# Softmax maxima as four extra contraction rows instead of a product of ones with a diagonal

### Which function is being tuned?

```python
GQA_HEADS, GQA_KV_HEADS, GQA_HEAD_DIM = 8, 2, 64
MLA_HEADS, MLA_NOPE_DIM, MLA_ROPE_DIM, MLA_V_DIM = 4, 64, 32, 64   # SEQ = 512, DEPTH = 2

def gqa one_block(qi):
    s = jnp.einsum('bkgqd,bskd->bkgqs', qi, k) * scale
    p = jax.nn.softmax(s, axis=-1)
    return jnp.einsum('bkgqs,bskd->bkgqd', p, v)

def mla one_block(args):
    s = (jnp.einsum('bhqd,bshd->bhqs', qn_i, k_nope) + jnp.einsum('bhqr,bsr->bhqs', qr_i, k_pe)) * scale
    p = jax.nn.softmax(s, axis=-1)
    return jnp.einsum('bhqs,bshd->bhqd', p, v)
```

### What was edited?

The row maxima no longer enter through a product of their own. TensorE multiplies nm (as the weights, 4 columns) with the identity, which turns the maxima into 4 rows of 128 in PSUM (`turn_maxima`). VectorE multiplies these rows with a 4x4 piece of the identity (`max_row`), which gives 4 rows of 512 in which row c holds the maxima of query chunk c and zeros elsewhere. They are written behind the 64 rows of a copy of the queries (`q3`, made by GpSimd in `q_again`), or behind the 96 rows of `mqf`, and the keys get four rows of ones behind theirs. The last product of each score tile then runs over 68 or 100 rows and adds the maxima. The product with `diag` and the operation that makes `diag` are gone, and the low part of the keys is written to one half of the partitions only.

```diff
-                def shift(h):
-                    pool.wait_ge(S["nmax"], lay * N_TILES + (h + 1) * TC)
+                def q_again(h):
+                    pool.wait_ge(S["q2hi"], lay * GH + h + 1)
                     if h >= 2:
                         pool.wait_ge(S["s_tile"], lay * N_TILES + (h - 1) * TC)
-                    nc.gpsimd.tensor_tensor(diag[:, h % 2, :].rearrange("p (c n) -> p c n", c=TC),
-                                            ident[:].unsqueeze(1).to_broadcast([P, TC, P]),
-                                            nm[:, h % 2, :].unsqueeze(2).to_broadcast([P, TC, P]),
-                                            ALU.mult).then_inc(S["shift"], 1)
+                    nc.gpsimd.tensor_copy(q3[0:GD, h % 2, :], qf[(h % 2) * GD:(h % 2 + 1) * GD, h // 2, :]
+                                          ).then_inc(S["q3"], 1)
+                    pool.wait_ge(S["q3"], lay * GH + h + 1)
...
+        ROW = lambda h: slice(GD, GD + TC) if h < GH else slice(MD, MD + TC)
...
+                def turn_maxima(h):
+                    pe.wait_ge(S["nmax"], lay * N_TILES + (h + 1) * TC)
+                    mm(ps[ROW(h), N_BANK(h, TC - 1), 0:P], nm[:, h % 2, :], ident[:], start=True, stop=True).then_inc(S["nm_tr"], 1)
...
                     if h < GH:
                         mm(ps[:, bank, :], ka[:, h // 4, keys], Q2[h % 3], start=True, stop=False)
-                        mm(ps[:, bank, :], kb[:, h // 4, keys], Q2[h % 3], start=False, stop=False)
+                    if sc == 0:
+                        if h < GH:
+                            pe.wait_ge(S["q3"], lay * GH + h + 1)
+                        elif h == GH:
+                            pe.wait_ge(S["m_one"], lay + 1)
+                        pe.wait_ge(S["nm_row"], lay * HEADS + h + 1)
+                    if h < GH:
+                        ins = mm(ps[:, bank, :], kb[row, h // 4, keys], q3[row, h % 2, :], start=False, stop=True)
                     else:
-                        mm(ps[:, bank, :], mkf[0:MD, h - GH, keys], mqf[0:MD, h - GH, :], start=True, stop=False)
-                    if sc == 0:
-                        pe.wait_ge(S["shift"], lay * HEADS + h + 1)
-                    mm(ps[:, bank, :], ones_r[:], diag[:, h % 2, :], start=False, stop=True).then_inc(S["s_tile"], 1)
+                        ins = mm(ps[:, bank, :], mkf[row, h - GH, keys], mqf[row, h - GH, :], start=True, stop=True)
+                    ins.then_inc(S["s_tile"], 1)
...
                         peaks(h + 1, [3])
                     scores(h, 3)
+                    if after:
+                        turn_maxima(h + 1)
                     if whole:
                         values(p, [2, 3])
...
+                def max_row(h):
+                    rows = ROW(h)
+                    dst = q3[rows, h % 2, :] if h < GH else mqf[rows, h - GH, :]
+                    if h == 0:
+                        dve.wait_ge(S["q3"], lay * GH + 1)
+                    dve.wait_ge(S["nm_tr"], lay * HEADS + h + 1)
+                    tt(dst.rearrange("p (c n) -> p c n", c=TC),
+                       ps[rows, N_BANK(h, TC - 1), 0:P].unsqueeze(1).to_broadcast([TC, TC, P]),
+                       ident[rows, rows].unsqueeze(2).to_broadcast([TC, TC, P]), ALU.mult).then_inc(S["nm_row"], 1)
...
                 for h in range(HEADS):
                     if h and h + 1 < HEADS:
                         maxima(h + 1)
+                    if h in (1, 2):
+                        max_row(h + 1)
                     if h in B7_FIRST and B7[B7_FIRST[h]][0] in ("pe", "v"):
                         bank7(B7_FIRST[h])
                     if h >= 4 and h % 2 == 0:
                         pair_out((h - 4) // 2)
+                        if h + 1 < HEADS:
+                            max_row(h + 1)
                     if h:
                         row_sums(h - 1)
+                    if h >= 3 and h % 2 and h + 1 < HEADS:
+                        max_row(h + 1)
```

More of the change, by code:

```diff
@@ L255, in build @@
             krs = sb("krs", [P, T], F32, s)
-            diag = sb("diag", [P, 2, T], F32R, s)
+            q3 = sb("q3", [P, 2, T], F32R, s)
             q2c = sb("q2c", [P, T], F32R, s)
@@ L289, in build @@
                 "ha_mm", "hu_copy", "he_mm", "ho_mm", "he_copy", "h_prod", "hc_mm", "h_done",
-                "q2hi", "q2lo", "m_hi", "n_tile", "nmax", "shift", "s_tile", "p_ready", "summed", "pv", "den_mm", "den_inv",
+                "q2hi", "q2lo", "q3", "m_hi", "m_one", "n_tile", "nmax", "nm_tr", "nm_row", "s_tile", "p_ready", "summed", "pv", "den_mm", "den_inv",
                 "y_pair", "q_roped",
@@ L575, in _ @@
                 pool.wait_ge(S["q2lo"], lay * GH + 2)
-                lo(lay * ITEMS + I_OUT, 0)
-                shift(0)
-                pool.wait_ge(S["shift"], lay * HEADS + 1)
+                q_again(0)
+                q_again(1)
                 q_lo(2)
                 pool.wait_ge(S["q2lo"], lay * GH + 3)
[L581 to L584, removed]
+                lo(lay * ITEMS + I_OUT, 0)
+                pool.wait_ge(S["lo_ready"], split(lay, I_OUT) + 2)
+                for h in range(2, GH):
+                    q_again(h)
+                    if h + 1 < GH:
                         q_lo(h + 1)
                         pool.wait_ge(S["q2lo"], lay * GH + h + 2)
-                    if h == GH - 1:
-                        lo(lay * ITEMS + I_OUT + 1, 1)
+                    if h == 3:
+                        nc.gpsimd.memset(mkf[MD:MD + TC, :, :], 1.0).then_inc(S["m_one"], 1)
+                        pool.wait_ge(S["m_one"], lay + 1)
+                lo(lay * ITEMS + I_OUT + 1, 1)
                 for n in range(I_OUT + 2, I_UP + 1, 2):
@@ L1193, in gate @@
                             peaks(0, [k])
+                        if t == WIN - 1 and k == DC - 1:
+                            turn_maxima(0)
                     tiles(lay, t, t % 2, W_BANK[t], DC, gh, gl, 0, True, True, cols, gate)
@@ L1313, in scores @@
                         pe.wait_ge(S["nstd"], lay * 7 + 6)
-                        pe.wait_ge(S["klo"], lay * 4 + 4)
+                        pe.wait_ge(S["klo"], lay * 3 + 3)
                     elif i == 1:
@@ L1319, in scores @@
                     keys = slice(sc * P, (sc + 1) * P)
+                    row = slice(0, ROW(h).stop)
                     if h < GH:
                         mm(ps[:, bank, :], ka[:, h // 4, keys], Q2[h % 3], start=True, stop=False)
-                        mm(ps[:, bank, :], kb[:, h // 4, keys], Q2[h % 3], start=False, stop=False)
-                    else:
-                        mm(ps[:, bank, :], mkf[0:MD, h - GH, keys], mqf[0:MD, h - GH, :], start=True, stop=False)
-                    if sc == 0:
-                        pe.wait_ge(S["shift"], lay * HEADS + h + 1)
-                    mm(ps[:, bank, :], ones_r[:], diag[:, h % 2, :], start=False, stop=True).then_inc(S["s_tile"], 1)
+                    if sc == 0:
[6 more added lines that the diff above has]
+                        ins = mm(ps[:, bank, :], kb[row, h // 4, keys], q3[row, h % 2, :], start=False, stop=True)
+                    else:
+                        ins = mm(ps[:, bank, :], mkf[row, h - GH, keys], mqf[row, h - GH, :], start=True, stop=True)
+                    ins.then_inc(S["s_tile"], 1)
                 if lay == 0:
@@ L1797, in klo @@
                         rows = slice(kv * GD, (kv + 1) * GD)
[L1798 to L1801, removed]
+                        dve.wait_ge(S["khi"], lay * 4 + 2 * kv + 2)
+                        stt(out=kb[0:GD, kv, :], in0=cv[rows, 0, :], scalar=GD ** -0.5, in1=ka[rows, kv, :].bitcast(F32),
+                            op0=ALU.mult, op1=ALU.subtract).then_inc(S["klo"], 1)
+                    copy(kb[GD:GD + TC, :, :].rearrange("p k t -> p (k t)"), ones[GD:GD + TC, 0:1].to_broadcast([TC, GKV * T])
+                         ).then_inc(S["klo"], 1)
+                def max_row(h):
[7 more added lines that the diff above has]
+                       ident[rows, rows].unsqueeze(2).to_broadcast([TC, TC, P]), ALU.mult).then_inc(S["nm_row"], 1)
                 def mla_lo(k):
@@ L1811, in maxima @@
                         if h >= 2 and qc == 0:
-                            dve.wait_ge(S["shift"], lay * HEADS + h - 1)
+                            dve.wait_ge(S["nm_tr"], lay * HEADS + h - 1)
                         dve.wait_ge(S["n_tile"], lay * N_TILES + h * TC + qc + 1)
@@ L1846, in _ @@
                         norm(5, [(cq[:, 0, :], par("mqa", 0)), (cq[:, 1, :], par("mqa", 1))])
+                        max_row(0)
                     if t == 0:
@@ L1894, in _ @@
                 maxima(1)
+                max_row(1)
                 mla_lo(0)
```

### What does the profiler show before the change?

How to read it: one execution, slowest core, us unless ns; L and a number is a source line. 1 busy time by engine, 2 the same in 40 slices (tenths; PEclk the granted TensorE clock), 3 DMA queues, 4 the chain that set the end, 5 groups by cost and what they waited for, 6 DMA issues and landing times. The chain is left out here.

```text
span 1439.8 us, 15494 instructions
## 1 busy us (share of the span) xinstructions
PE 1376.6 (96%) x5988; PEld 1034.9 (72%) x5988; DVE 919.4 (64%) x992; ACT 587.3 (41%) x864; POOL 554.9 (39%) x287
## 2 busy tenths in 40 slices
PE   7999989989999999999989998998999999999998
PEld 5587654368888888788866785444788888887886
DVE  6766866556787787611196778665478778784213
ACT  6322355444544444422252315454355443433223
POOL 3222333027444444444552214320474444444443
PEclk9999999999999999999999999999999999999999
DMA  7212301012233333233332212110322333333332
GB/s 258 85 30 66 81 10 52 1 44 74 82 94 103 88 101 90 83 104 95 99 132 56 62 40 65 30 30 1 88 61 87 100 91 95 95 87 93 95 95 85
DMA packets 205538, 112.53 MB, mean 78 GB/s; under 512 B 15303, under 2 KB 202425, under 8 KB 204570
## 3 DMA queue, kind: packets, MB, share of 16 engines
q1 hardware_dynamic: 205466, 111.54, 26.8%
HBM read 105.63 MB, written 2.10 MB: 75 GB/s over the span
## 5 line engine op out<-in xcount | busy, mean ns | idle before, releaser
L528 POOL TENSOR_TENSOR wl<-raw,wh 128x1024 fp32r<-128x1024 f32 x174 | 427.1, 2456 | 689.0 <-ACT wh L612 688.9
L612 ACT ACTIVATE wh<-raw 128x1024 fp32r<-128x1024 f32 x174 | 184.3, 1060 | 536.2 <-PE ps L1139 499.7
L1137 PE MATMUL ps<-gh,wh 128*128 128x512 f32 (+1 forms) x848 | 341.8, 403 | 5.1 <-POOL wl L528 5.1
L1138 PE MATMUL ps<-gl,wh 128*128 128x512 f32 (+1 forms) x848 | 335.8, 396 | 0.0
L1139 PE MATMUL ps<-gh,wl 128*128 128x512 f32 (+1 forms) x848 | 335.6, 396 | 0.0
L1137 PEld LDWEIGHTS ps<-gh,wh 128*128 128x128 f32 (+1 forms) x848 | 159.1, 188 | 48.7 <-issue 8.2
L1138 PEld LDWEIGHTS ps<-gl,wh 128*128 128x128 f32 (+1 forms) x848 | 159.3, 188 | 40.4 <-issue 2.4
L1139 PEld LDWEIGHTS ps<-gh,wl 128*128 128x128 f32 (+1 forms) x848 | 159.3, 188 | 38.9
L1598 DVE TENSOR_TENSOR acc<-acc,sq 128x512 f32<-128x512 f32 x24 | 60.6, 2524 | 192.5 <-ACT sq L656 192.3
L2029 DVE SCALAR_TENSOR_TENSOR cv<-pad,pm,cv 128x512 f32<-128x512 f32 x88 | 127.3, 1446 | 69.6 <-ACT cv L988 69.6
L1137 PE MATMUL ps<-fh,wh 128*128 128x512 f32 x308 | 121.7, 395 | 0.7 <-POOL wl L528 0.7
(11 more groups left out here) (282 smaller groups left out, 2253.5 us busy)
## 6 DMA issues: line engine op xcount, KB each, us to landing
raw<-w_up SPq DMA_DIRECT2D x86, 512.0 KB, 3.8
raw<-w_down SPq DMA_DIRECT2D x32, 512.0 KB, 3.8
raw<-w_in SPq DMA_DIRECT2D x30, 512.0 KB, 3.9
raw<-w_out SPq DMA_DIRECT2D x16, 512.0 KB, 4.0
raw<-w_down SPq DMA_DIRECT2D x16, 384.0 KB, 3.3
xio<-x SPq DMA_DIRECT2D x4, 512.0 KB, 4.2
win<-c_win SPq DMA_DIRECT2D x2, 1024.0 KB, 5.5
TF<-c_tf SPq DMA_DIRECT2D x2, 1024.0 KB, 8.8
```

The costliest lines, as they stand in the source:

```text
L528: nc.gpsimd.tensor_tensor(l, raw[:, slot, :], h.bitcast(F32), ALU.subtract).then_inc(S["lo_ready"], 1)
L612: A(xh[:] if third(lay, n) else wh[:, slot, :], raw[:, slot, :], ACT.Copy).then_inc(S["hi_ready"], 1)
L1137: mm(ps[0:cols, bank, :], w_hi, x_hi, start=start and k == 0, stop=False)
L1138: mm(ps[0:cols, bank, :], w_hi, x_lo, start=False, stop=False)
```

### How fast was the old version?

| | |
|---|---|
| device time, median of 3 runs | 1438.76 us (1437.94 to 1442.1) |
| the profiled execution's own time / its span | 1441.58 / 1439.8 us |
| PE (TensorE matmul) busy | 1376.6 us, 96% |
| DVE (VectorE) busy | 919.4 us, 64% |
| ACT (ScalarE) busy | 587.3 us, 41% |
| POOL (GpSimd) busy | 554.9 us, 39% |
| mean granted TensorE clock | 0.987 |

### Did it help?

Slower: a run takes 1.6% more time than it did.

The kernel with the maxima as contraction rows took 1464.58 us (median of 4 runs, 1458.01 to 1468.51) against 1438.35 us before (4 runs): slower, ratio 1.016 with a 95% interval of 1.014 to 1.0181. The profiled execution is the quickest of the four, 1458.01 us with a span of 1456.2 us; it shows 16.4 us of the difference, as the profiled execution of the kernel before, 1441.58 us, is 3 us above its median.

What follows compares the result with a forecast made beforehand. TensorE was taken to bound the attention stretches, busy 18.73 of 20 us. The terms -22 - 5 + 5 + 10 + 5 summed to -7 us, giving 1432 us, with a range of 1422 to 1443.

Steps and rivals of the forecast that it cites:

- products taken out: TensorE in attention: 96 products with the diagonal removed, 0.23 us start to start each, saving 22 us.
- waits for GpSimd gone: TensorE's waits for GpSimd's diagonal (4.5 us) and the low queries (2.5 us) mostly go, counted as 5 us saved.
- turning: TensorE: 24 small fp32 products added, estimated at 0.2 us each, costing 5 us.
- a stand ahead of each turning: TensorE waits for the last maximum: about 0.5 us in 16 grouped-query heads, 0.2 in latent ones, costing 10 us.
- VectorE's added work: 24 operations, about 0.7 us each, mostly hidden, but uncovered at each layer's attention start and delaying some reductions: 5 us.
- The danger that was named: VectorE late with last maximum in most heads: stand 1.2 us, not 0.5, clock falls, about 1446 us; slower overall 0.14.

### Why was the prediction wrong?

The prediction was 1432 us, faster, from a sum of -22 (products taken out), -5 (waits for GpSimd gone), +5 (turning), +10 (a stand ahead of each turning) and +5 (VectorE's added work). The kernel took 1464.58 us against 1438.35 us, ratio 1.016.

**The main cause.** In the odd steps VectorE's order has, ahead of the row of maxima of the next head, the sum of the probabilities of the last one. That sum overwrites what TensorE's denominators still read, so it waits for them. TensorE makes the denominators right before the product that needs the row. So the two engines, which were to run beside each other, run one after the other: denominators, sum (1.22 us), row (0.69 us), product. The trace of the changed kernel has 19.3 us of TensorE waiting for the row; 18.0 us of them stand in 8 odd steps, 2.2 us each. With the row moved ahead of the sum the kernel took 1444.85 us (ratio 1.0026, from 1.016) and the waiting for the row was 1.3 us. With the order as it was but a second tile for the sum, so that it no longer waits for the denominators, it took 1442.54 us (1.0011). And the same order put into the kernel before (TensorE waits for an operation as long as the row, behind that sum), with nothing else of the change, made it 17 us slower (1.0118), while the wait for the sum without such an operation behind it made it 6.8 us slower (1.0047). So this order holds 1.2 to 1.5 of the 1.6% that the change cost.

**The step that failed.** The prediction said that VectorE's 24 new operations, 0.7 us each, are mostly hidden behind values and denominators. The size was right, 0.69 us. By durations the rest would hold too: 1.2 us of sum and 0.7 us of row fit beside 1.9 us of denominators, and the kernel with the second sum tile does just that. What the prediction left out is when VectorE may start: the diff puts the row behind `row_sums`, and `row_sums` has a wait on the denominators. The trace of the kernel before showed it, in its timeline:

```profile
228.05 1.94 PE L1455 MATMUL ps<-tsum,ones_r 128*64 128x512 f32 x8
...
230.10 1.66 DVE L1825 TENSOR_TENSOR tsum<-probT 128x1024 f32<-128x1024 f32 x1 [1.95 <-PE ps L1455]
```

VectorE idles 1.95 us ahead of the sum (L1825) and is released by the denominators (L1455). That cost nothing as long as nobody needed what stood behind it. The Trainium skill, PSUM — Partial Sum Buffer, section "Engine vs sequencer instructions", says that VectorE's queue is strictly first in, first out; the trace agrees: the turned maxima were there from about 211.2 us on, and the row was made at 215.83.

**The saving was over-sized.** 96 products at a start-to-start of 0.23 us are 22 us of TensorE's time, and the prediction took all of it as saved, since TensorE was busy 18.73 of 20 us. With these products left out of the kernel before, and nothing added, it was only 8 us faster (0.9945). TensorE's waits in attention grew by 9.0 us in that run, and the clock there fell from 0.97 and 0.98 to 0.95, 5 us more. That run still made the diagonal and waited for it, and 3.9 of the 9.0 us are waits for GpSimd that the changed kernel has not; what the products are worth without these waits was not measured. A busy share of 94% is pipelined matmuls, whose records overlap, between short waits for reductions and exponentials.

**The terms that were added.** The turning costs 0.31 us from its start to the next product's (191.50 to 191.81 us in the trace), 7.4 us for 24, against 5 us forecast. The gap ahead of it is there: from the start of the last score product to that of the turning 0.72 us (199.47 to 200.19 us), where before the next product came 0.34 us after (204.32 to 204.66 us); that is 0.4 us in a head, near the 0.5 forecast. But the listed wait is only 4.1 us, and the kernel before with a milder form of this stand, 0.15 us in every head, was not slower (0.9991, interval 0.9977 to 1.0005); what the full stand costs by itself was not measured. The waits for GpSimd went as forecast, 4.5 and 2.5 us to none and 0.2.

**The danger that was named** was VectorE late with the last maximum in most heads and a falling clock, at 1446 us. The direction came true, most of the mechanism did not: what VectorE was late with was the row. Two parts of it were there. TensorE's waits for reductions grew from 5.3 to 9.6 us, the longest from 1.5 to 3.7. And the clock fell: in the profiled execution it went in attention from 0.97 and 0.98 to 0.92 and 0.96, in length times missing clock (one minus the granted clock) from 5.5 to 14.4 us, 9 us more. That fall cannot be put down to the waits for the row, since most of it stayed when they were gone: with the row ahead of the sum 0.94 and 0.93 were granted (14.8 us missing), with the second sum tile 0.95 and 0.94 (12.2 us). The lowest place in the first layer stands behind the 3.73 us (204.02 to 207.75 us) that TensorE waited for a reduction. From the windows view, first of the kernel after, then of the kernel with the second sum tile, in which nothing waits for the row there:

```profile
200.00:205.00 5.00, 3.84 (x16) 1.63 (x16) 4.29 (x7) 2.31 (x4) 1.07 (x2) 1.00 0.00 0
205.00:210.00 5.00, 2.25 (x5) 1.82 (x6) 4.12 (x6) 0.57 (x2) 1.55 (x1) 0.71 0.21 48
210.00:215.00 5.00, 4.89 (x13) 1.05 (x11) 0.98 (x2) 1.13 (x3) 0.61 (x1) 0.60 0.01 4
```

```profile
205.00:210.00 5.00, 2.21 (x5) 1.82 (x6) 4.12 (x6) 0.57 (x2) 1.58 (x1) 0.75 0.20 47
210.00:215.00 5.00, 5.00 (x14) 1.25 (x13) 4.30 (x6) 0.98 (x3) 1.31 (x1) 0.57 0.02 5
```

In the kernel after TensorE was busy 2.25 of 5 us from 205 us on, and the mean granted clock of that stretch and the next was 0.71 and 0.60 (1.00 is 2.4 GHz, 0.50 is 1.2 GHz): the denominators, 1.94 us elsewhere, took 3.32 us. With the second sum tile they took 3.47 us there. The Trainium skill, TensorE: Matmul & The Clock Gate, section "What's actually happening", says that a monitor sets the clock by how busy the array has been of late; these rows agree.

**The balance** of the profiled execution's two attention stretches, +18.8 us: listed waits +24.5 (18.4 to 42.9), clock +9, turning +7.4, products taken out -22, together +18.9. It closes, but the terms are not independent and the clock is read to two digits, so it is an account and no proof. The 4 executions of this kernel spread over 10 us, and the profiled one is the quickest, with 16.4 us of span more than before where the medians differ by 26 us; how the rest divides was not traced.

**What stays open** is the small remainder: with the order mended the kernel was still level with the kernel before or up to 0.4% slower, where the products alone are worth 8 us. In the kernel with the second sum tile the two attention stretches are 221.6 us long, against 220.0 before:

```profile
176.40:286.70 110.30, 95.78 (x349) 43.40 (x347) 78.52 (x105) 57.31 (x100) 21.61 (x15) 0.95 0.07 20
883.90:995.20 111.30, 96.79 (x349) 43.88 (x347) 78.47 (x105) 57.23 (x100) 21.61 (x15) 0.94 0.07 20
```

Against the saved products stand there the turning (7.4 us), 6.7 us more of missing clock (12.2 against 5.5) and 10.6 us more of listed waits (29.0 against 18.4). Of these waits the largest new ones are for the first latent projection's operands (5.7 us, which the kernel before has not) and for the reductions (9.6 us against 5.3; with the row ahead of the sum 12.0). They were not taken apart by runs.

### What carries over to other kernels?

When an operation is put into an engine's order between others, look not at the durations of those ahead of it but at what each of them waits for; if one waits for work that runs just before the consumer of the new operation, the two engines take turns, and the wait comes back at every step. An idle time in front of an operation that costs nothing today becomes a cost as soon as something urgent stands behind it: put the urgent one ahead, or give the waiting one a buffer of its own.

Time taken off the busiest engine is an upper bound of the gain. Here a third of it was left (8 of 22 us), because the engine reached its neighbours' results earlier and its clock fell.

### What did the runs show of the hardware?

GpSimd and VectorE held each other up where their operations overlapped: the one that began later ended about as if it had begun when the earlier one was done. The subtraction that makes `ckl` took VectorE 0.68 us before, and 1.75 us in both layers after. From the timeline of the kernel after, where GpSimd makes the low part of the queries (L558) between VectorE's sum of probabilities (L1855) and this subtraction (L1837):

```profile
204.21 1.22 DVE L1855 TENSOR_TENSOR tsum<-probT 128x1024 f32<-128x1024 f32 x1
...
204.53 2.02 POOL L558 TENSOR_TENSOR q2c<-qf,q2c 64x512 fp32r<-64x512 f32 x1 [3.91 <-ACT q2c L790]
205.34 1.75 DVE L1837 TENSOR_TENSOR ckl<-ckv,ckh 128x512 fp32r<-128x512 f32 x1
207.02 1.27 DVE L1845 TENSOR_REDUCE nm<-ps 128x1 f32<-128x512 f32 x2
...
207.75 0.80 PE L1308 MATMUL ps<-ka,q 128*128 128x512 f32 x1 [3.73 <-DVE nm L1845]
```

The sum, GpSimd's operation and the subtraction each have two operands in SBUF. The sum kept its usual 1.22 us and ended at 205.43. GpSimd's operation, begun beside it, ended 1.12 us later, at 206.55; it took 2.02 us in all, and 1.27 us with no such operation beside it (at 180.36 us). The subtraction, begun at 205.34, ended at 207.09, 0.54 us after GpSimd. The second layer has the same three durations. So in these places the two engines took turns, and did not share. GpSimd had been freed of the diagonal and came earlier to this task, and the reductions behind `ckl` came 1.1 us later for it, which is part of the 3.73 us that TensorE waited. The Trainium skill, GPSIMD Engine Reference, section "Specifications", says that GpSimd shares its SBUF interfaces with VectorE and contends with instructions that read two SBUF inputs; the trace agrees, by 0.68 against 1.75 us.
